# Gate and up of the second token part as seven half-block products, with the first part's end moved ahead of them

**Profile.** The page is one execution under the profiler, slowest core; times in us unless marked ns, Lnnn a source line. Parts: engine busy times, 40 slices in busy tenths (PEclk is TensorE's granted clock), DMA queues, the critical chain, the costliest instruction groups (busy, mean ns, idle before and its releaser), DMA issues.

```text
span 1682.5 us, 26901 instructions
## 1 busy us (share of the span) xinstructions
PE 1602.2 (95%) x9331; PEld 1366.3 (81%) x9331; DVE 1119.4 (67%) x2430; ACT 703.9 (42%) x1351; POOL 240.7 (14%) x391
## 2 busy tenths in 40 slices
PE   7989998998899999999999999999999999999897
PEld 5978997973445555567888999899999999999897
DVE  6677866377787988877665555765555555557856
ACT  4544443354366755565444333422222222222642
POOL 0000000121333332463442010000000000000000
PEclk9999999999999999999999999999999999999998
DMA  6331222242434433323322242122212212222223
GB/s 220 122 100 51 77 72 75 81 154 66 154 107 132 139 118 100 91 74 117 93 87 81 76 151 76 62 81 76 74 64 75 75 62 75 75 65 91 89 76 116
DMA packets 53584, 158.32 MB, mean 94 GB/s; under 512 B 9776, under 2 KB 15408, under 8 KB 53472
## 3 DMA queue, kind: packets, MB, share of 16 engines
q1 hardware_dynamic: 38608, 121.37, 21.8%
q0 software_dynamic: 14864, 35.53, 6.9%
HBM read 147.10 MB, written 9.76 MB: 93 GB/s over the span
## 4 chain that ended last, share of the span: by engine, by line
PE 49%; DVE 4%; ACT 1%; issue 1%; DVEq 0%; ACTq 0%
PE ps L2242 26%; PE ps L2427 9%; PE ps L926 8%; PE ps L1696 1%; DVE wl L628 1%; ACT wh L621 1%; PE ps L1727 1%; PE ps L1650 1%; PE ps L1714 1%; DVE TN_b L742 1%; PE ps L1675 1%; PE ps L1676 1%; PE ps L2295 0%; DVE xl_b L752 0%; DVE Y_out_b L2800 0%
## 5 line engine op out<-in xcount | busy, mean ns | idle before, releaser
L621 ACT ACTIVATE wh<-wr 128x1024 fp32r<-128x1024 f32 x172 | 181.8, 1057 | 431.0 <-PE ps L2242 215.6
L628 DVE TENSOR_TENSOR wl<-wr,wh 128x1024 fp32r<-128x1024 f32 x172 | 210.3, 1223 | 222.1 <-ACT wh L621 221.7
L2242 PE MATMUL ps<-xh_b,wh 128*128 128x336 f32 x960 | 305.6, 318 | 7.4 <-DVE wl L628 3.3
L2242 PE MATMUL ps<-xl_b,wh 128*128 128x336 f32 x960 | 305.8, 319 | 0.0
L2242 PE MATMUL ps<-xh_b,wl 128*128 128x336 f32 x960 | 303.9, 317 | 0.0
L2242 PEld LDWEIGHTS ps<-xh_b,wh 128*128 128x128 f32 x960 | 181.5, 189 | 9.6 <-DVE wl L628 4.0
L2242 PEld LDWEIGHTS ps<-xh_b,wl 128*128 128x128 f32 x960 | 181.6, 189 | 0.3
L2242 PEld LDWEIGHTS ps<-xl_b,wh 128*128 128x128 f32 x960 | 181.3, 189 | 0.0
L926 PE MATMUL ps<-x_a,wr 128*128 128x384 f32 x384 | 145.6, 511 | 1.0 <-DVE H L1056 1.0
L926 PE MATMUL ps<-xh_a,wh 128*128 128x384 f32 x368 | 127.1, 345 | 3.2 <-ACT Z L971 2.6
L926 PE MATMUL ps<-xl_a,wh 128*128 128x384 f32 x368 | 126.2, 343 | 0.4 <-DVE H L1056 0.4
(11 more groups left out here) (447 smaller groups left out, 3186.9 us busy)
## 6 DMA issues: line engine op xcount, KB each, us to landing
wr<-in_weights SPq DMA_DIRECT2D x212, 512.0 KB, 3.4
pages<-in_d_pages POOLq DMA_DIRECT2D x64, 128.0 KB, 2.4
values<-in_d_pages POOLq DMA_DIRECT2D x64, 128.0 KB, 2.4
pages<-in_c_pages POOLq DMA_DIRECT2D x128, 32.0 KB, 2.1
H<-in_xT SPq DMA_DIRECT2D x8, 336.0 KB, 8.7
H<-in_xT POOLq DMA_DIRECT2D x8, 336.0 KB, 4.0
out_y<-Y_out_b SPq DMA_DIRECT2D x8, 336.0 KB, 2.4
H<-in_xT SPq DMA_DIRECT2D x8, 192.0 KB, 5.7
```

Of the source, the lines that this page charges most:

```text
L621: nc.scalar.activation(wh[:, slot], wr[:, slot], ACT.Copy).then_inc(w_hi, 1)
L628: nc.vector.tensor_tensor(wl[:, slot], wr[:, slot], wh[:, slot].bitcast(f32), ALU.subtract).then_inc(w_lo, 1)
L2242: last = nc.tensor.matmul(bank(first_bank + c)[:, 0:CB], w, x, start=k == 0 and t == 0, stop=k == KC - 1 and t == 2)
```

**Old kernel.**

- time, median of 3: 1686.19 us (1683.64 to 1686.48)
- span of the profiled execution: 1682.5 us
- PE busy: 1602.2 us (95%)
- PE weight load busy: 1366.3 us (81%)
- DVE busy: 1119.4 us (67%)
- ACT busy: 703.9 us (42%)
- POOL busy: 240.7 us (14%)
- granted TensorE clock, 900 to 1660 us: 0.97 to 1.00

**Reference program.**

```python
h = h + concat(y_a, y_b, y_c, y_d) @ w_out
xn2 = rmsnorm(h, norm_ffn)
g_conv, new_ffn = causal_dwconv(ffn_buf, xn2 @ w_gate, conv_ffn)   # 1024 -> 2816, width 3
h = h + (silu(g_conv) * (xn2 @ w_up)) @ w_down                     # 2816 -> 1024
gate = sigmoid(rmsnorm(h, norm_ple) @ w_ple_gate)
h = h + (p @ w_ple) * gate
y = rmsnorm(h, norm_final)
```

**Change tried.** Input blocks are taken as two halves of four (A, B), columns as two halves (left, right), and gate and up as two outputs. Sums and differences of these quarters are formed, of the normed rows once and of the weights for each chunk by GpSimd (four 128x512 operations), and seven products of four input blocks and 336 columns replace eight; VectorE adds them up. The seven weight operands of a chunk are split one by one (128x512) into a ring of five places. Both weight blocks of the next chunk are loaded into one pair of raw tiles once the sixth operand of this chunk is split. Four of the eight down products of a pair stand in each chunk's cycle, in a row between the fifth and the sixth product, with two bank pairs in turn. One VectorE addition now takes 672 columns. The convolution's first tap moves from VectorE to ScalarE; edges and tails move to GpSimd. The first part's embedding product and gate and its final norm now stand ahead of the second part's MLP, and the loops are unrolled. The core of the diff:

```diff
--- before.py
+++ after.py
...
+        RING_SLOT, DOWN_SLOT = (NFIRST + 15) % 3, ((NFIRST + 16) % 3, (NFIRST + 17) % 3)
+        ring_at = [AT_RING + 2 * HALF * r for r in range(3)]
+        W_hi = [at(f"W_hi{r}", [P, KC // 2, P], a, f32r) for r, a in enumerate(ring_at)]
+        W_lo = [at(f"W_lo{r}", [P, KC // 2, P], a + HALF, f32r) for r, a in enumerate(ring_at)]
+        for r in range(2):
+            W_lo.append(at(f"W_lo{3 + r}", [P, KC // 2, P], AT_W + 2 * HALF * RING_SLOT + HALF * r, f32r))
+            W_hi.append(at(f"W_hi{3 + r}", [P, KC // 2, P], AT_W + 3 * KC * P + 2 * HALF * RING_SLOT + HALF * r, f32r))
+        RING = len(W_hi)
...
+        def pe_gates_a(pe):
+            pe_ple_a(pe, 0)
+            pe_ple_a(pe, 1)
+            norm_ffn_b.pe_sums(pe)
+            pe_ple_a(pe, 2)
+            pe_ple_a(pe, 3)
+            norm_ffn_b.pe_bcast(pe)
             for m in range(KC):
-                n = PL + m // 4
-                if m % 4 == 0:
-                    pe.wait_ge(w_lo, split_no(n) + 1)
-                for c in range(2):
-                    v = 2 * m + c
-                    if v >= 4:
-                        pe.wait_ge(ple_cp, KC + v - 3)
-                    for q in range(2):
-                        cols = slice(c * CB, (c + 1) * CB)
-                        for t in range(3):
-                            w, x = three(t, n % 3, (ph_b[:, q, cols], pl_b[:, q, cols]), 4 * q + m % 4)
-                            last = nc.tensor.matmul(bank(2 + v % 4)[:, 0:CB], w, x, start=q == 0 and t == 0, stop=q == 1 and t == 2)
-                    last.then_inc(ple_mm, 1)
+                if m == 5:
+                    for k in range(4, KC):
+                        pe_ple_a(pe, k)
+                pe_gate_a(pe, m)
...
+        PRODUCTS = 7
+        FIRST_HALF, SECOND_HALF = slice(0, KC // 2), slice(KC // 2, KC)
+        LEFT, RIGHT = slice(0, CB), slice(CB, NB)
...
+        def weight_operand(i):
+
+            return {0: wup[:, FIRST_HALF], 3: wup[:, SECOND_HALF], 5: wgate[:, SECOND_HALF]}.get(i) if i in (0, 3, 5) else wsum[{1: 0, 2: 1, 4: 2, 6: 3}[i]][:, :, :]
+
+        def pool_sums(pool, f):
+
+            pool.wait_ge(gu_in, 32 * (f + 1))
+            if f:
+                pool.wait_ge(op_lo, PRODUCTS * f)
+            n = 4 * f
+            nc.gpsimd.tensor_tensor(wsum[0][:, :, :], wgate[:, FIRST_HALF], wgate[:, SECOND_HALF], ALU.add).then_inc(sums_set, 1)
+            pool.wait_ge(sums_set, n + 1)
+            nc.gpsimd.tensor_tensor(wsum[1][:, :, :], wsum[0][:, :, :], wup[:, FIRST_HALF], ALU.subtract).then_inc(sums_set, 1)
+            nc.gpsimd.tensor_tensor(wsum[2][:, :, :], wup[:, FIRST_HALF], wgate[:, FIRST_HALF], ALU.subtract).then_inc(sums_set, 1)
+            pool.wait_ge(sums_set, n + 2)
+            nc.gpsimd.tensor_tensor(wsum[3][:, :, :], wup[:, SECOND_HALF], wsum[1][:, :, :], ALU.subtract).then_inc(sums_set, 1)
+
+        def act_op_hi(act, f, i):
+            if f >= FC:
+                return
+            q = PRODUCTS * f + i
+            if q >= RING:
+                act.wait_ge(op_mm, q - RING + 1)
+            elif q == 3:
+                act.wait_ge(ga_mm, 6)
+            if i in (0, 3, 5):
+                act.wait_ge(gu_in, 32 * (f + 1))
+            else:
+                act.wait_ge(sums_set, 4 * f + {1: 1, 2: 2, 4: 3, 6: 4}[i])
+            nc.scalar.activation(W_hi[q % RING][:, :, :], weight_operand(i), ACT.Copy).then_inc(op_hi, 1)
+
+        def dve_op_lo(dve, f, i):
+            if f >= FC:
+                return
+            q = PRODUCTS * f + i
+            dve.wait_ge(op_hi, q + 1)
+            nc.vector.tensor_tensor(W_lo[q % RING][:, :, :], weight_operand(i), W_hi[q % RING][:, :, :].bitcast(f32), ALU.subtract).then_inc(op_lo, 1)
+
+        def product_bank(f, i):
+            return bank((f % 2, 3, 2, f % 2, 2, (f + 1) % 2, 3)[i])[:, 0:CB]
+
+        def pe_product(pe, f, i):
+            q = PRODUCTS * f + i
+            pe.wait_ge(op_lo, q + 1)
+            if f == 0:
+                pe.wait_ge(x_lo, i + 1)
+                if i == 0:
+                    pe.wait_ge(s_gate_a, KC)
+                if i == 1:
+                    pe.wait_ge(h_ple_a, 6)
+            if i == 0 and f:
+                pe.wait_ge(gate_set, 2 * f)
+            if i == 0 and f >= 2:
+                pe.wait_ge(act_mul, f - 1)
+            if i == 1 and f:
+                pe.wait_ge(u_sums, 3 * f)
+            if i == 2 and f:
+                pe.wait_ge(u_sums, 3 * f - 1)
+            if i == 3:
+                pe.wait_ge(u1_set, f + 1)
+            if i == 4:
+                pe.wait_ge(u_sums, 3 * f + 1)
+            if i == 5 and f:
+                pe.wait_ge(act_mul, f)
+            if i == 6:
+                pe.wait_ge(gate_set, 2 * f + 1)
+            first = i in (0, 1, 2, 5)
+            for k in range(KC // 2):
+                for t in range(3):
+                    w, x = (W_hi, W_lo, W_hi)[t][q % RING][:, k], (X_hi, X_hi, X_lo)[t][i][:, k]
+                    last = nc.tensor.matmul(product_bank(f, i), w, x, start=first and k == 0 and t == 0, stop=k == KC // 2 - 1 and t == 2,
+                                            skip_group_check=not first)
+            last.then_inc(op_mm, 1)
+
+        def down_step(f, j):
+            return 4 * (f - 2) + j
+
+        def down_banks(m):
+            return 4 + 2 * (m % 2)
+
+        def pe_down(pe, f, j):
+            if f < 2:
+                return
+            g, m, n, slot = f // 2 - 1, 4 * (f % 2) + j, down_step(f, j), DOWN_SLOT[f % 2]
+            if j == 0:
+                pe.wait_ge(dn_lo, f - 1)
+            if m == 0:
+                pe.wait_ge(b_lo, 2 * g + 2)
+            if n == 0:
+                norm_final_a.until(pe, norm_final_a.xn, KC)
+            if n >= 2:
+                pe.wait_ge(h_ffn, n - 1)
+            for c in range(2):
+                cols = slice(c * CB, (c + 1) * CB)
+                for q in range(2):
+                    for t in range(3):
+                        w, x = three(t, slot, (ah_b[:, g % 2, q, cols], al_b[:, g % 2, q, cols]), 4 * q + j)
+                        last = nc.tensor.matmul(bank(down_banks(m) + c)[:, 0:CB], w, x, start=q == 0 and t == 0, stop=q == 1 and t == 2)
+            last.then_inc(d_mm, 1)
+
+        def pe_cycle(pe, f):
+            pe_product(pe, f, 0)
+            pe_product(pe, f, 1)
+            pe_product(pe, f, 2)
+            if f == 0:
+                norm_final_a.pe_sums(pe)
+            pe_product(pe, f, 3)
+            pe_product(pe, f, 4)
+            if f == 0:
+                norm_final_a.pe_bcast(pe)
+            for j in range(4 if f < FC - 1 else 1):
+                pe_down(pe, f, j)
+            pe_product(pe, f, 5)
+            pe_product(pe, f, 6)
+            if f == FC - 1:
+                for j in range(1, 4):
+                    pe_down(pe, f, j)
...
+        def act_first_copy(act, f):
+            act.wait_ge(op_mm, PRODUCTS * f + 1)
+            if f >= 2:
+                act.wait_ge(b_lo, f - 1)
+            nc.scalar.activation(gu_b[f % 2][:, LEFT], product_bank(f, 0), ACT.Copy).then_inc(u1_set, 1)
...
+        def act_cycle(act, f):
+            if f:
+                act_mlp_hi(act, f - 1)
+            if f == 0:
+                act_x_hi(act, 4)
+            act_first_copy(act, f)
+            act_op_hi(act, f, 5)
+            if f == 0:
+                act_x_hi(act, 5)
+                norm_final_a.act_root(act)
+            act_op_hi(act, f, 6)
+            if f == 0:
+                act_x_hi(act, 6)
+            act_op_hi(act, f + 1, 0)
+            act_down_hi(act, f + 1)
+            act_op_hi(act, f + 1, 1)
+            act_op_hi(act, f + 1, 2)
+            act_op_hi(act, f + 1, 3)
+            act_tap(act, f)
+            act_silu(act, f)
+            act_op_hi(act, f + 1, 4)
+
+        def dve_second_sum(dve, f):
+            u = gu_b[f % 2]
+            dve.wait_ge(op_mm, PRODUCTS * f + 3)
+            dve.wait_ge(u1_set, f + 1)
+            nc.vector.tensor_tensor(u[:, RIGHT], product_bank(f, 2), u[:, LEFT], ALU.add).then_inc(u_sums, 1)
+
+        def dve_third_sum(dve, f):
+            u = gu_b[f % 2]
+            dve.wait_ge(op_mm, PRODUCTS * f + 5)
+            dve.wait_ge(u_sums, 3 * f + 1)
+            nc.vector.tensor_tensor(u[:, LEFT], product_bank(f, 4), u[:, LEFT], ALU.add).then_inc(u_sums, 1)
+
+        def dve_gate_right(dve, f):
+            e, u, ps = ge_b[f % 2], gu_b[f % 2], product_bank(f, 1)
+            dve.wait_ge(u_sums, 3 * f + 2)
+            if f >= 2:
+                dve.wait_ge(tails_set, f - 1)
+            nc.vector.tensor_tensor(e[:, 2 + CB:2 + NBP], ps[:, 0:REST], u[:, 0:REST], ALU.add)
+            nc.vector.tensor_tensor(by_sample(e[:, 2 + NBP:], 6)[:, :, 2:6], by_sample(ps[:, REST:CB], DT), by_sample(u[:, REST:CB], DT),
+                                    ALU.add).then_inc(gate_set, 1)
+
+        def dve_gate_left(dve, f):
+            dve.wait_ge(op_mm, PRODUCTS * f + 6)
```

(231 more changed lines are left out.)

634 lines of the change are left out of this document (261 added, 373 removed).

**Outcome.** New time over old: 1.0249, so slower.

The kernel after takes 1727.27 us (median of 4, 1719.91 to 1728.97) against 1684.91 us before: ratio 1.0249, 95% interval 1.0224 to 1.0274. It is 42 us slower.

The account below looks back on a forecast made before the run. A loop of waits through VectorE, the load and matmuls, not TensorE alone, was to bound the second part's MLP. Its +24 us, with the terms outside, was summed to about +17 us: 1703 us, range 1668 to 1730 us.

Parts of the forecast that it names:

- The ring over the load: Second part's MLP: loop of VectorE work, next chunk's load and matmuls sets the cycle, some 23.4 us, 1.2 us above before.
- VectorE's end of a chunk: In the loop, from the sixth product's end through gate addition, down split, taps and operand splits: 8.4 us.
- a wait ahead of the second operand: In the loop, GpSimd's sum; with semaphores it takes the cycle from 22.5 to some 23.4 us.
- the step that failed: Outside the cycles: hidden norm waits give about 10 us; row operands and last downs cost that and some 10 more.
- norm waits: Moving the first part's end hides them, a gain of about 10 us.
- the row operands and the last down products: Row operands and the last downs behind the last cycle give back about 10 us and some 10 us more.
- +24 for 20 cycles: Second part's MLP: each cycle 1.2 us above before, over 20 cycles +24 us.
- -8 for the first two: First two cycles, without downs but with row operands, take about 36 us, 8 below before.
- all other terms as entered: First two cycles, norm waits, row operands and last downs, beside the ring's +24 in the sum of about +17 us.

**Why the prediction was right in direction and too small.**

**Main cause.** The kernel became 42 us slower (1684.9 to 1727.3 us) because TensorE, which ran the second part's gate, up and down without a gap before (480.9 of 481.1 us busy), now waits in every cycle (one chunk's seven products and four down products). The change saves 12 of 144 matmuls of a chunk; 22 chunks of 132 at 154 ns are 447 us, but the stretch of gate, up and down takes 520.3 us. The waits come from the load and from the order of VectorE's work around it: with the gate and up weights loaded only once and one VectorE addition moved forward, the same number of matmuls, VectorE operations and GpSimd sums ran with TensorE busy throughout, the cycle fell from 23.05 to 20.59 us and the kernel to 1672.3 us, 55 us less. That kernel leaves the other loads out and computes other gates; it shows where the time is, not a finished repair.

**The ring over the load: right.** The prediction added up a loop through VectorE's end of a chunk, the load, the first operand's split, the down addition and three runs of 12 matmuls, and gave about 23.4 us for a cycle. Measured were 23.05, against 22.2 before. Its parts held: VectorE's end of a chunk was forecast at 8.4 us and took 7.9 in a cycle read piece by piece (1310.0 to 1333.1 us); 4.8 us were forecast for two blocks and 4.9 measured; 3.8 from there to the end of the down addition and 4.4 measured, as the first operand's split took 1.16 us; and 5.5 for the matmuls and 5.8 measured. Taking the loads out brought the cycle to 21.56 us and the kernel to 1695.1 us, 32 us less, with VectorE's and GpSimd's work unchanged.

**A second ring that it did not see.** Once the load was out, TensorE still waited 0.9 us in each cycle, for VectorE's addition of the seventh product, whose bank the next chunk's second product wants and which stood behind the convolution and a split. Moving it ahead gave 22.8 us more. This did not change the forecast, as the ring over the load was the longer one, but it makes single repairs weak: with the first down addition and two sums moved ahead of the loaded operand, and nothing else changed, the kernel took 1716.2 us, 11 us less, and with the seventh product's addition moved too, every load in place, 1708.5 us.

**GpSimd's sums: seen for one wait, missed as a brake.** The prediction counted them only as a wait ahead of the second operand. They also slow the VectorE operations at their side whose inputs both lie in SBUF. With the weight sums cut to 8 of 128 columns the first operand's split took 0.69 instead of 1.16 us, the cycle 22.5 us, and the kernel 1704.6 us, 22.7 us less. With the row sums cut to 8 of 336 columns the first product started 15 us sooner and the kernel took 1715.6 us, 11.6 us less.

**Outside the cycles: the step that failed.** The prediction credited about 10 us for norm waits hidden by moving the first part's end, and charged some 20 for the row operands and the last down products, +10 together. Measured, the stretch ahead of the first gate/up product, which holds the moved end and the row operands, grew by 37.9 us, and the stretches behind the MLP shrank by 36.6: +1.3, nothing gained. The last down products, 18.8 us behind the last cycle, came on top: +20.1 us. GpSimd's row sums ran in the stretch ahead of the first product and held up VectorE, which was busy for 55.8 of its 64.9 us; cut to 8 columns they gave back 15 us of it. How much of it the lower granted clock there cost (0.87 against 0.94) was not measured apart. And the first part's gate no longer stands between the last down product and the second part's gate, where the second part's norm was taken at its side: from the last embedding product (1639.6 us) to the gate's main run (1654.9 us) the chain after goes through VectorE's scaling and splitting, with TensorE at work on the first gate product only as far as the rows come.

**The sum.** The forecast was +17 us, but its own terms as worded (+24 for 20 cycles, -8 for the first two, -10 for the norm waits, +10 and +10 for row operands and the last downs) add up to +26: 9 us were lost in the adding. Measured over the same parts, each cycle counted from its first product: the first two took 36.1 us (1108.9 to 1145.0), where two chunks before took 44.3, -8.2 as forecast. The next 20 took 465.4 us (to 1610.4) against 443.2, +22.2: 0.89 for each, and 4 more in the first of them, whose second product waited 4.7 us for VectorE. The last pair's downs took 18.8 us for 14.8 of matmuls, with a load on the chain (4.3 us from 1610.6 us) that is issued only when its slot is free. Two terms were not in the forecast: before, the first product ran partly ahead of its stretch, which made it 6.4 us shorter than 22 full chunks (487.5 us), and the kernel after was 2.4 us later already at the end of the output projection. So -8.2 + 22.2 + 18.8 + 1.3 + 6.4 + 2.4 is 42.9 us, the difference of the two spans. The first two cycles and the other 20 were sized within 2 us each. The forecast missed 26 us: 9 by the adding, 10 by the moved end with the row operands and the last downs, 9 by the two terms left out, less the 2 us by which the cycles were better than forecast. The right direction came from the ring; all other terms as entered (-7 us) pointed the other way, and measured +20.7.

**What to carry to other kernels.**

A saving on an engine without gaps is worth its full size only while the ring of waits around it stays shorter than its new, shorter cycle: add up that ring (through every in-order queue, the load among them) before the change, and then the next ring behind it, since here the second was only 1.5 us shorter. Add up the stages outside the ring as well: about half of the loss here stood there. In an in-order queue, an operation that frees a buffer for the bottleneck belongs ahead of one that waits for a transfer. And sums handed to an idle engine are not free: here GpSimd's cost VectorE time that stood in the ring.

**What the runs showed of the hardware.**

A VectorE tensor_tensor whose two inputs lie in SBUF is held up beside a GpSimd tensor_tensor that reads SBUF: 128x384 took 2.88 instead of 0.57 us, and 128x1024 took 4.07 instead of 1.23 us. The two ended 0.4 and 1.1 us after the GpSimd operation at their side did (1075.39 and 1078.72 us), a little less than the time they take alone. It goes the other way too: GpSimd's 128x512 sum took 2.60 us at 1082.69 us, beside a VectorE split that ran until 1084.15 us, and 1.29 us at 1184.35 us. A VectorE addition of 128x384 with an input in PSUM was not held up: 0.54 us among the slow ones and 0.55 us without the sums. The Trainium skill states this in "SBUF — State Buffer", section "SBUF: two separate sides": VectorE and GpSimd share one pair of ports, taken for a whole instruction, and a VectorE operation with two SBUF inputs competes for it with a GpSimd operation that reads SBUF. The traces of this case agree with that.

Of two 512 KB loads issued 0.4 us apart the first landed 3.6 us after its issue and the second 4.5 us after its own (medians of 22): the pair took 4.9 us in one cycle (1317.92 to 1322.83 us), and the second landed about 1.3 us after the first.
